# Gate-and-up products of two FFN layers as seven block products over quarters of the tokens

### What does this kernel compute?

```
def swiglu(h, w_gate, w_up, w_down):
    return (jax.nn.silu(h @ w_gate) * (h @ w_up)) @ w_down
...
xp = xp + rmsnorm(swiglu(rmsnorm(xp, g[2]), *fw), g[3])
xs = xs + rmsnorm(swiglu(rmsnorm(xs, g[2]), *fw), g[3])
```

### What does the change do?

In steps 2 to 21 of both layers (20 `units` a layer) the gate and the up product of one inner tile are treated as one matrix product of two by two blocks. Weight blocks: a11 and a12 are the gate tile's first and second four contraction tiles, a21 and a22 those of the up tile. Token blocks: b11, b12 (first half of the contraction), b21, b22 (second half), where the second index picks quarters 0 and 2 or quarters 1 and 3 of 288 tokens. Seven block products are made in place of eight (Winograd's form of Strassen's scheme):

- weight forms s1 = a21 + a22, s2 = s1 - a11, s3 = a11 - a21, s4 = a12 - s2, for each unit anew, on VectorE (`form`), in fp32 before the split into parts;
- token forms t1 to t4, once a layer, on ScalarE and VectorE (`t_begin`, `t_form`), each with four tiles of 576 tokens. Their high parts are made by ScalarE, their low parts by VectorE (t1, t3) and GpSimd (t2, t4). They lie where y lay, so the first of them waits until x has been stored;
- each product is 2 groups of 288 columns by 4 contraction tiles by 3 matmuls, into a pair of PSUM banks (x, z, and y alternating). Three intermediate sums are copied to SBUF by ScalarE (`copy`), the others are added by VectorE (`gate_first`, `up_second`, `gate_second`) or accumulate in PSUM.

The weights are loaded in four DMAs of half a tile (256 KB) for each unit instead of two of a whole one. The loop covers two units. Steps 0 and 1 keep their products, with the work on t1 to t4 and on the first unit put between; `stage_project_y` only waits on other semaphores. The rest of the kernel is as before.

The core of the diff (left out: the set-up of the class, the views of buffers, `gate_second` and the two `middle` functions, which are like the ones shown, GpSimd's loop, and the hand-over to the stage that follows):

```
--- before.py
+++ after.py
...
+QW, HALF = T // 4, KD // 2 * P
+FORMS = ("a11", "s1", "s2", "a12", "s3", "s4", "a22")
+BLOCKS_OF = dict(a11="b11", s1="t1", s2="t2", a12="b21", s3="t3", s4="b22", a22="t4")
+SUMS_OF = dict(a11="y", s1="z", s2="y", a12="x", s3="y", s4="z", a22="y")
+N_FORMS = len(FORMS)
...
+    def load(self, sp, u, names):
+        c = self.c
+        for name in names:
+            r, h = int(name[1]) - 1, int(name[2]) - 1
+            if isinstance(u, int) and u == 0:
+                sp.wait_ge(c.w_hi_ready, self.unit0 - 1 + r)
+                sp.wait_ge(c.w_lo_ready, self.unit0 - 1 + r)
+            elif name == "a11":
+                sp.wait_ge(self.formed, 4 * (u - 1) + 3)
+            elif name == "a21":
+                sp.wait_ge(self.lo_split, N_FORMS * (u - 1) + 5)
+            elif name == "a12":
+                sp.wait_ge(self.formed, 4 * (u - 1) + 4)
+            else:
+                sp.wait_ge(self.lo_split, N_FORMS * (u - 1) + 7)
+            tile = 2 * (self.first_tile + u) + r
+            src = self.w[ds(tile, 1), :, h * HALF:(h + 1) * HALF].rearrange("a p c -> (a p) c")
+            row = (self.unit0 + r) % 2
+            sp.dma_start(c.w_raw[:, row, h * HALF:(h + 1) * HALF], src).then_inc(self.raw_loaded[name], 16)
...
+    def products(self, pe, u, par, first=False):
+        c = self.c
+        for k, name in enumerate(FORMS):
+            pe.wait_ge(self.hi_ready, N_FORMS * u + k + 1)
+            pe.wait_ge(self.lo_split, N_FORMS * u + k + 1)
+            if k == 0:
+                if first:
+                    pe.wait_ge(self.lead.factor_ready, BLOCKS)
+                else:
+                    pe.wait_ge(self.mid_made, self.n_mid + 2 * (u - 2) + 1)
+            if k == 1:
+                if first:
+                    pe.wait_ge(self.mid_made, self.n_mid - 2)
+                else:
+                    pe.wait_ge(self.sum_read, 3 * u)
+            if k == 2:
+                pe.wait_ge(self.copied, 3 * u + 1)
+                if first:
+                    pe.wait_ge(self.mid_made, self.n_mid)
+            if k == 3 and not first:
+                pe.wait_ge(self.sum_read, 3 * (u - 1) + 1)
+            if k == 4:
+                pe.wait_ge(self.copied, 3 * u + 3)
+            if k == 6:
+                pe.wait_ge(self.sum_read, 3 * u + 2)
+            block = BLOCKS_OF[name]
+            out = self.bank(SUMS_OF[name], par)
+            hi, lo = self.ring(k, 0), self.ring(k, 1)
+            for g in range(2):
+                for j in range(KD // 2):
+                    if first and g == 0 and block[0] == "t":
+                        q = int(block[1]) - 1
+                        pe.wait_ge(self.t_hi, 4 * q + j + 1)
+                        pe.wait_ge((self.t_lo_dve, self.t_lo_pool)[q % 2], 4 * (q // 2) + j + 1)
+                    cols = slice((j % 2) * P, (j % 2 + 1) * P)
+                    wh, wl = hi[:, j // 2, cols], lo[:, j // 2, cols]
+                    xh, xl = self.moving(block, 0, j, g), self.moving(block, 1, j, g)
+                    begins, ends, goes_on = k in (0, 1, 3) and j == 0, j == KD // 2 - 1, k not in (0, 1, 3)
+                    c.nc.tensor.matmul(out[:, g, 0:QW], wh, xh, start=begins, stop=False,
+                                       skip_group_check=goes_on)
+                    c.nc.tensor.matmul(out[:, g, 0:QW], wh, xl, start=False, stop=False, skip_group_check=goes_on)
+                    mm = c.nc.tensor.matmul(out[:, g, 0:QW], wl, xh, start=False, stop=ends, skip_group_check=goes_on)
+            mm.then_inc(self.product, 1)
...
+    def split_hi(self, act, u, k):
+        name = FORMS[k]
+        if name[0] == "a":
+            self.raw_ready(act, u, name)
+        else:
+            act.wait_ge(self.formed, 4 * u + int(name[1]))
+        self.ring_free(act, u, k)
+        self.c.nc.scalar.activation(self.ring(k, 0), self.raw(name), AF.Copy, scale=WSCALE).then_inc(self.hi_ready, 1)
+    def split_lo(self, dve, u, k):
+        dve.wait_ge(self.hi_ready, N_FORMS * u + k + 1)
+        self.c.nc.vector.scalar_tensor_tensor(self.ring(k, 1), self.raw(FORMS[k]), WSCALE, self.ring(k, 0),
+                                              ALU.mult, ALU.subtract).then_inc(self.lo_split, 1)
+    def form(self, dve, u, n):
+        v, raw = self.c.nc.vector, self.raw
+        if n == 1:
+            self.raw_ready(dve, u, "a21")
+            self.raw_ready(dve, u, "a22")
+            at_least(dve, self.lo_split, N_FORMS * (u - 1) + 6)
+            ins = v.tensor_tensor(raw("s1"), raw("a21"), raw("a22"), ALU.add)
+        elif n == 2:
+            self.raw_ready(dve, u, "a11")
+            dve.wait_ge(self.formed, 4 * u + 1)
+            dve.wait_ge(self.lo_split, N_FORMS * u + 2)
+            ins = v.tensor_tensor(raw("s2"), raw("s1"), raw("a11"), ALU.subtract)
+        elif n == 3:
+            dve.wait_ge(self.formed, 4 * u + 2)
+            ins = v.tensor_tensor(raw("s3"), raw("a11"), raw("a21"), ALU.subtract)
+        else:
+            self.raw_ready(dve, u, "a12")
+            dve.wait_ge(self.lo_split, N_FORMS * u + 4)
+            ins = v.tensor_tensor(raw("s4"), raw("a12"), raw("s2"), ALU.subtract)
+        ins.then_inc(self.formed, 1)
+    def t_form(self, dve, js):
+        v, c, up = self.c.nc.vector, self.c, KD // 2
+        def did(ins, q, j):
+            self.t_count[q, j] = len(self.t_count) + 1
+            ins.then_inc(self.t_made, 1)
+        for j in js:
+            dve.wait_ge(self.t_first, j + 1)
+            did(v.scalar_tensor_tensor(self.t_slot(0, j), self.half(c.y[:, j, :], 1), self.gain(j), self.t_slot(2, j),
+                                       ALU.mult, ALU.subtract), 0, j)
+        for j in js:
+            dve.wait_ge(self.t_made, self.t_count[0, j])
+            did(v.scalar_tensor_tensor(self.t_slot(1, j), self.half(c.y[:, up + j, :], 1), self.gain(up + j),
+                                       self.t_slot(0, j), ALU.mult, ALU.subtract), 1, j)
+        for j in js:
+            dve.wait_ge(self.t_made, self.t_count[1, j])
+            did(v.scalar_tensor_tensor(self.t_slot(3, j), self.half(c.y[:, up + j, :], 0), self.gain(up + j),
+                                       self.t_slot(1, j), ALU.mult, ALU.subtract), 3, j)
+            did(v.tensor_tensor(self.t_slot(2, j), self.t_slot(1, j), self.t_slot(2, j), ALU.subtract), 2, j)
+    def t_split_hi(self, act, q):
+        for j in range(KD // 2):
+            act.wait_ge(self.t_made, self.t_count[max(q, 1) if q < 2 else 2, j])
+            self.c.nc.scalar.copy(self.t_parts(q, 0, j), self.t_slot(q, j)).then_inc(self.t_hi, 1)
+    def t_split_lo(self, engine, q):
+        tt, ready = ((self.c.nc.vector, self.t_lo_dve), (self.c.nc.gpsimd, self.t_lo_pool))[q % 2]
+        for j in range(KD // 2):
+            engine.wait_ge(self.t_hi, 4 * q + j + 1)
+            tt.tensor_tensor(self.t_parts(q, 1, j), self.t_slot(q, j), self.t_parts(q, 0, j), ALU.subtract
+                             ).then_inc(ready, 1)
+    def copy(self, act, u, par, n):
+        k, bank, place = {"a": (0, "y", "a"), "d": (1, "z", "d"), "b": (2, "y", "b")}[n]
+        act.wait_ge(self.product, N_FORMS * u + k + 1)
+        if isinstance(u, int) and u == 0:
+            if n == "d":
+                act.wait_ge(self.mid_lo, self.n_mid)
+        else:
+            act.wait_ge(self.mid_lo, self.n_mid + 2 * (u - 2) + (1 if n == "a" else 2))
+        self.c.nc.scalar.copy(self.place(par, place), self.bank(bank, par)[:, :, 0:QW]).then_inc(self.copied, 1)
+    def silu(self, act, u, par, h):
+        place = self.place(par, "ab"[h])
+        act.wait_ge(self.scaled, 2 * u + h + 1)
+        self.c.nc.scalar.activation(place, place, AF.Silu).then_inc(self.sil, 1)
...
+    def scalar(self, act, mid_hi):
+        def body(u, par, first, last):
+            self.split_hi(act, u, 5)
+            if not first:
+                self.silu(act, u - 1, 1 - par, 1)
+            self.copy(act, u, par, "a")
+            self.split_hi(act, u, 6)
+            if not first:
+                self.high(act, mid_hi, u - 1, 1 - par, 0)
+            self.copy(act, u, par, "d")
+            if not last:
+                self.split_hi(act, u + 1, 0)
+            if not first:
+                self.high(act, mid_hi, u - 1, 1 - par, 1)
+            self.copy(act, u, par, "b")
+            if not last:
+                self.split_hi(act, u + 1, 1)
+                self.split_hi(act, u + 1, 2)
+            self.silu(act, u, par, 0)
+            if not last:
+                self.split_hi(act, u + 1, 3)
+                self.split_hi(act, u + 1, 4)
+        body(0, 0, True, False)
+        self.each(act, body)
...
+    def gate_first(self, dve, u, par):
+        v, place, factor = self.c.nc.vector, self.place(par, "a"), self.half(self.c.acc[:, :], 0)
+        dve.wait_ge(self.product, N_FORMS * u + 4)
+        v.tensor_tensor(place, place, self.x[:, :, 0:QW], ALU.add).then_inc(self.sum_read, 1)
```

(107 more changed lines are left out.)

317 lines of the change are left out of this document (214 added, 103 removed).

### What did one profiled run look like?

How to read it: one execution, slowest core, us unless ns; L and a number is a source line. 1 busy time by engine, 2 the same in 40 slices (tenths; PEclk the granted TensorE clock), 3 DMA queues, 4 the chain that set the end, 5 groups by cost and what they waited for, 6 DMA issues and landing times. The chain is left out here.

```text
span 3087.5 us, 46161 instructions
## 1 busy us (share of the span) xinstructions
PE 2965.9 (96%) x17674; PEld 1767.9 (57%) x17674; DVE 1396.1 (45%) x2154; ACT 915.0 (30%) x1727; POOL 800.2 (26%) x775
## 2 busy tenths in 40 slices
PE   7899999999999999799999999999879999999997
PEld 4565565666666666455565565555445666666664
DVE  6465337222222111879659659559572222221113
ACT  4232235222222111345325325325342222221111
POOL 2021104222222000537317307317233222221001
...
GB/s 124 53 28 22 29 72 133 41 48 42 47 48 49 47 47 46 133 62 25 68 65 23 70 69 18 76 63 16 66 143 44 44 48 41 48 45 52 47 56 114
DMA packets 78964, 178.28 MB, mean 58 GB/s; under 512 B 15216, under 2 KB 43504, under 8 KB 78704
## 3 DMA queue, kind: packets, MB, share of 16 engines
q1 hardware_dynamic: 78832, 176.50, 18.0%
...
...
## 5 line engine op out<-in xcount | busy, mean ns | idle before, releaser
L149 PE MATMUL f_gu<-x_hi,w_hi 128*128 128x384 f16 x2112 | 691.9, 328 | 12.0 <-DVE x_lo L635 9.4
L150 PE MATMUL f_gu<-x_lo,w_hi 128*128 128x384 f16 x2112 | 692.3, 328 | 0.0
L151 PE MATMUL f_gu<-x_hi,w_lo 128*128 128x384 f16 x2112 | 692.0, 328 | 0.0
L133 DVE SCALAR_TENSOR_TENSOR w_lo<-w_raw,w_hi 128x1024 f16<-128x1024 f32 (+1 forms) x151 | 201.0, 1331 | 373.5 <-ACT w_hi L122 373.5
L151 PE MATMUL f_dn<-f_mid_hi,w_lo 128*128 128x384 f16 x1056 | 344.2, 326 | 0.0
L150 PE MATMUL f_dn<-f_mid_lo,w_hi 128*128 128x384 f16 x1056 | 344.2, 326 | 0.0
L149 PE MATMUL f_dn<-f_mid_hi,w_hi 128*128 128x384 f16 x1056 | 344.2, 326 | 0.0
L149 PEld LDWEIGHTS f_gu<-x_hi,w_hi 128*128 128x128 f16 x2112 | 207.4, 98 | 155.8 <-DVE x_lo L635 9.8
L150 PEld LDWEIGHTS f_gu<-x_lo,w_hi 128*128 128x128 f16 x2112 | 207.4, 98 | 140.7 <-issue 7.3
L151 PEld LDWEIGHTS f_gu<-x_hi,w_lo 128*128 128x128 f16 x2112 | 207.6, 98 | 138.4 <-issue 2.9
L122 ACT ACTIVATE w_hi<-w_raw 128x1024 f16<-128x1024 f32 (+1 forms) x151 | 167.9, 1113 | 219.3 <-PE f_dn L151 194.1
...
## 6 DMA issues: line engine op xcount, KB each, us to landing
w_raw<-in_gate_up SPq DMA_DIRECT2D x88, 512.0 KB, 3.5
w_raw<-in_ssm_w SPq DMA_DIRECT2D x56, 512.0 KB, 3.6
...
w_raw<-in_ab_w_in SPq DMA_DIRECT2D x18, 512.0 KB, 3.6
ss_state<-in_state SPq DMA_DIRECT2D x32, 256.0 KB, 3.8
out_new_state<-ss_state SPq DMA_DIRECT2D x32, 256.0 KB, 2.3
...
```

The lines of the kernel that those rows point to most:

```text
L133: self.nc.vector.scalar_tensor_tensor(self.w_lo[:, u % 2, 0:cols], self.w_raw[:, u % 2, 0:cols], WSCALE, self.w_hi[:, u % 2, 0:cols], ALU. ...
L149: self.nc.tensor.matmul(out, wh, xh, start=(first and k == 0), stop=False)
L150: self.nc.tensor.matmul(out, wh, xl, start=False, stop=False)
L151: mm = self.nc.tensor.matmul(out, wl, xh, start=False, stop=(last and k == k_tiles - 1))
```

### How long did it take before?

| what | value |
| --- | --- |
| median of three runs | 3097.11 us (3095.83 to 3098.27) |
| span of the profiled execution | 3087.5 us |
| TensorE busy | 2965.9 us, 96% |
| VectorE busy | 1396.1 us, 45% |
| ScalarE busy | 915.0 us, 30% |
| GpSimd busy | 800.2 us, 26% |
| mean granted TensorE clock | 0.978 |

### What did the forecast say?

The prediction took TensorE's matmul columns to bound the gate-and-up loop, with waits put in front of TensorE as the risk. Median 3097.1 us, minus 112.0 in the steps, plus 38.7 in the lead, gave 3023.8 us, range 2998 to 3056.

### Faster or slower?

The edit saved 2.5% of the run time.

| | before | after |
|---|---|---|
| median of the runs | 3096.47 us (4, 3095.0 to 3098.27) | 3019.77 us (4, 3018.72 to 3020.79) |
| span of the profiled execution | 3087.5 us | 3016.9 us (timed at 3018.72) |

The ratio is 0.9752, 95% interval 0.9738 to 0.9766: 76.7 us faster. The forecast was 3023.8 us (2998 to 3056), faster with a chance of 0.92. The traces place the saving: from the first TensorE matmul of gate-and-up to the first of the down stage, the two layers together take 1078.2 us before (526.9 and 551.3) and 1001.9 after (491.2 and 510.7), 76.4 us less. So the saving lies in the changed stage.

The account below looks back on a forecast made before the run.

Parts of the forecast that it names:

- A step of 20.60 us, 2.80 saved: Gate-and-up loop: 168 matmuls of 288 columns at 122.6 ns replace 144 of 384; 40 steps save 112.0 us.
- The loop's waits: In a loop step, TensorE's waits for copies and sums cost nothing; least slack 1.95 us, at the up sum.
- rival B: The a22 load carries the loop: its 17.4 us chain grows to 21.5, 0.9 us more a step, 3060 us; chance 0.12.
- The lead, 38.7 us: Steps 0 and 1: token work delays TensorE, 19.7 us in layer 0, 13.2 in layer 1, plus 5.8 for smaller terms.
- The clock's 1.7 us a layer: In the lead, TensorE's clock is granted 0.50 after a wait, matmuls run at half pace; 1.7 us lost a layer.
- 1.2 us a layer at the fifth product: In the lead, the fifth product waits on copies behind GpSimd's low parts; 1.2 us added a layer.
- 9.6 us around the span: Runs' median 3097.1 us exceeds the profiled span of 3087.5 by 9.6, taken to lie around the span and stay untouched.
- The lock-out: In the lead, GpSimd locks VectorE out of operations with two SBUF inputs: an add takes 1.27 us instead of 0.54.
- The hand-over at nothing: Hand-over to the down stage: weight splitting lies under the last products and costs nothing; uncovered, some 5 us a layer.
- A: Rival: the lead hides beside VectorE's waits and the clock stays up, so only 18 us remain; 3003 us; chance 0.14.
- C: Rival: loop engines and load in series make 22.4 us a step, saving 1.0 each; 3096 us, no change; chance 0.07.
- D: Rival: weight loads don't overlap, staying in each pair at 288 columns; 24.6 us a step, 3184 us; chance 0.01.

Follow-up runs that it names:

- no_tokens: Kernel after without forming, casting or splitting the four token arrays; their products read plain blocks of x, so it computes something else; 2983.24 us.
- eight_products: Kernel after with the 24 matmuls of the seventh product issued twice in each unit, so it computes something else; 3137.06 us.
- load_twice: Kernel after with each a22 weight block but the first loaded twice, one load behind the other; 3076.14 us.
- forms_later: Kernel after with the first eight token arrays formed after all multiplies of step 0 instead of ahead of the first up multiply; 3020.8 us.

### Why was the prediction right?

- **A step of 20.60 us, 2.80 saved.** Right: 20.57 on the chip; no_tokens gives 111.7 for the 112.0 us, eight_products 2.93 us for a product of 2.94. The price of 288 columns, drawn from rows at 384 and 512, was right to half a nanosecond (122.1 for 122.6).
- **The loop's waits cost nothing.** Right in effect, too short in the chain behind it: 17.4 us forecast, 19.4 by load_twice. VectorE's low parts of a22 and a12 take 1.77 and 1.48 us beside GpSimd in place of 0.69, since I had laid GpSimd's work into VectorE's pauses; that is 1.9 us of it, and some 1 us (an estimate) is spread over the rest of the walk. The load was faster than taken (2.6 for 3.8 us), which gave part of it back. The room was 1.2 us a step, and rival B nearer than its chance said.
- **The lead, 38.7 us.** Right: 36.5 by no_tokens, and 35.6 as what the two stages lack of 112.0. Before the clock's terms it was to be 19.7 in layer 0 and 13.2 in layer 1; the starts of the second product say the same. In the time of the kernel before (2.4 and 30.4 us added) they are 554.75 and 2355.8, for 554.7 and 2355.9. That the first 6.4 us are no extra is forms_later's result. Of the four waits two were of the 9 to 12 us that were to be the sign (11.13 and 9.51), the others were 5.74 and 5.41.
- **The clock's 1.7 us a layer.** It is there: 48 matmuls behind 552.40 take 7.20 us at granted clock 0.81, 1.3 us more than 48 x 0.1226. In layer 1 the product behind the wait takes 5.22 us (2325.43 to 2330.65, granted clock 0.55), 2.3 more than 2.94. The mean is 1.8.
- **1.2 us a layer at the fifth product.** Wrong, a small term: TensorE came there at 562.57 behind a lead that was late anyway. GpSimd's low parts held ScalarE's copy for 4.25 us and not TensorE, if by 0.2 us only.
- **9.6 us around the span.** Wrong in what it is, here and where the profile before is described: the timed executions lie 1.8 us (after) and 2.1 to 2.2 us (before) above their own spans. The rest was that the profiled execution of before was a short one; on the chips used later its times went from 3087.77 to 3098.73. The total was not hurt, since the sum starts from the median of the runs and the 9.6 us drop out of it.
- **The lock-out.** Right, and borne out twice: 2.75 against 5.85 us for four low parts, and eight in 5.43 us when VectorE has them all. The Trainium skill (GPSIMD Engine Reference, Key points) says that the two contend when instructions have two SBUF inputs; this trace agrees, and adds the price.
- **The hand-over at nothing.** Right: from the first down matmul on, both layers keep the places that steps and lead give them (38.1 us earlier in layer 0, of which 2.4 were there from the start).
- **Rivals.** A needs a lead of 18 us; it was 36.5. C needs steps of 22.4. D, weight loads that stay in each pair, is refuted by 819 matmuls in 100 us. The rule of the Trainium skill (TensorE: Matmul & The Clock Gate, Back-to-back issue gap), by which fewer columns in more matmuls would have saved nothing, does not hold for this kernel: it is 122.1 ns at 288 columns.
